# The second expert table: 512 row gathers replaced by two whole reads and a weight matrix built on the chip

**Trace summary.** The page is one execution under the profiler, slowest core; times in us unless marked ns, Lnnn a source line. Parts: engine busy times, 40 slices in busy tenths (PEclk is TensorE's granted clock), DMA queues, the critical chain, the costliest instruction groups (busy, mean ns, idle before and its releaser), DMA issues.

```text
span 2452.3 us, 25155 instructions
## 1 busy us (share of the span) xinstructions
PE 1907.1 (78%) x6530; PEld 1011.2 (41%) x6530; DVE 1448.4 (59%) x3631; ACT 617.2 (25%) x1409; POOL 1294.6 (53%) x1476
## 2 busy tenths in 40 slices
PE   6997887999987987888776776767677666666677
PEld 3543437898885563434332222222222222222222
DVE  2198824787776476455555656546466654665652
ACT  3154301333324321222122211212122122212112
POOL 1100002222220066667677777777777777777774
PEclk9999898999998998999999988998999999998989
DMA  6133335545544299999899999999999999999997
GB/s 215 47 118 123 116 93 136 138 126 140 139 106 165 57 329 360 328 336 367 318 346 366 359 365 340 361 357 329 360 342 356 352 356 337 364 358 337 373 344 264
DMA packets 318280, 657.50 MB, mean 268 GB/s; under 512 B 71776, under 2 KB 172224, under 8 KB 317888
## 3 DMA queue, kind: packets, MB, share of 16 engines
q0 software_dynamic: 150336, 552.67, 60.7%
q1 hardware_dynamic: 167808, 103.36, 14.9%
HBM read 633.40 MB, written 22.54 MB: 267 GB/s over the span
## 4 chain that ended last, share of the span: by engine, by line
PE 31%; issue 19%; DMA 18%; DVE 12%; POOL 7%; another core or an unknown queue 7%; ACT 3%; SPq 2%; POOLq 0%; DVEq 0%; ACTq 0%; PEldq 0%
PE bank L1568 13%; DMA arena<-in_peer_v_dram,arena 12%; POOL arena L1277 7%; PE bank L2048 6%; DMA arena<-in_peer_u_dram,arena 3%; PE bank L1176 2%; DMA arena<-in_w_mod_dram 1%; DVE arena L1550 1%; PE bank L1580 1%; PE bank L989 1%; PE bank L997 1%; PE bank L2050 1%; PE bank L972 1%; PE bank L856 1%
## 5 line engine op out<-in xcount | busy, mean ns | idle before, releaser
L1568 PE MATMUL bank<-arena 128*128 128x512 f32 x2048 | 1035.9, 645 | 384.8 <-DMA arena<-in_peer_v_dram,arena 202.5
L1550 DVE CUSTOM_DVE_ANT_0 arena<-arena 128x1024 f32<-128x1024 f32 x512 | 622.6, 1225 | 406.8 <-DMA arena<-in_peer_u_dram,arena 359.1
L1568 PEld LDWEIGHTS bank<-arena 128*128 128x128 f32 x2048 | 385.3, 202 | 1030.5 <-issue 864.4
L1277 POOL DMA_INDIRECT arena<-in_peer_v_dram,arena x512 | 590.8, 1154 | 242.2 <-issue 124.5
L1277 POOL DMA_INDIRECT arena<-in_peer_u_dram,arena x512 | 565.5, 1104 | 177.1 <-issue 142.3
L1310 ACT ACTIVATE arena<-arena 128x128 f32<-128x128 f32 x512 | 194.5, 399 | 926.8 <-PE bank L1568 513.3
L2048 PE MATMUL bank<-arena 128*128 128x512 f32 x432 | 207.2, 611 | 9.2 <-PEq L400 6.3
L606 POOL TENSOR_TENSOR arena<-arena 64x256 f32<-64x256 f32 x12 | 7.6, 631 | 233.1 <-DMA arena<-tri_scratch 233.1
L2048 PEld LDWEIGHTS bank<-arena 128*128 128x128 f32 x432 | 84.4, 197 | 83.2 <-issue 74.1
L1580 PE MATMUL bank<-arena 128*128 128x384 f32 x256 | 85.1, 489 | 2.9 <-issue 1.6
L1176 PE MATMUL bank<-arena 128*128 128x512 f32 x128 | 58.1, 611 | 12.3 <-DMA arena<-in_w_out_dram 12.3
(11 more groups left out here) (299 smaller groups left out, 2327.1 us busy)
## 6 DMA issues: line engine op xcount, KB each, us to landing
arena<-in_w_mod_dram SPq DMA_DIRECT2D x24, 1024.0 KB, 7.0
arena<-in_peer_wq_dram SPq DMA_DIRECT2D x32, 512.0 KB, 8.1
arena<-in_w_in_dram SPq DMA_DIRECT2D x27, 512.0 KB, 4.1
arena<-kr_scratch SPq DMA_DIRECT2D x96, 128.0 KB, 3.5
arena<-in_peer_u_dram,arena POOLq DMA_INDIRECT x512
arena<-in_peer_v_dram,arena POOLq DMA_INDIRECT x512
bk_scratch<-arena POOLq DMA_DIRECT2D x8, 768.0 KB, 3.7
kr_scratch<-arena POOLq DMA_DIRECT2D x8, 768.0 KB, 5.5
```

Source lines behind the costliest of these rows:

```text
L1277: pool.indirect_dma_start(ring[:, j % RING, :], None, table, bass.IndirectOffsetOnAxis(ap=idx[:, hi % 4, j:j + 1].bitcast(U32), axis=0)).t ...
L1550: nc.vector.tensor_tensor_reduce(u_ring[:, j % RING, :], u_ring[:, j % RING, :], h2cur, 1.0, 0.0, ALU.mult, ALU.add, acts[:, h % 2, j:j + ...
L1568: m = nc.tensor.matmul(PO[h][:, :], diag[:, j % 4], v_ring[:, j % RING, 512 * h:512 * h + 512], start=hp == 0 and j == 0, stop=hp == HEADS ...
```

**Timings so far.**

| what | us |
| --- | --- |
| median of 3 runs | 2448.47 (2446.68 to 2463.05) |
| the profiled execution: its own time, its span | 2454.01, 2452.3 |
| busy TensorE, VectorE, ScalarE, GpSimd | 1907.1, 1448.4, 617.2, 1294.6 |
| queue of the indirect DMAs | 552.67 MB, 60.7% of the engines' span |
| other hardware queue | 103.36 MB, 14.9% |

**Reference program.**

```python
def chunk_fn(hc):                                   # 128 tokens at a time
    q = (hc @ wq).reshape(PEER_CHUNK, PEER_HEADS, 2, D_HALF)
    s = jnp.einsum('chsd,hskd->chsk', q, subkeys)
    vals, idx = lax.top_k(s, PEER_TOPK)             # 16 of 128, twice
    cand = vals[:, :, 0, :, None] + vals[:, :, 1, None, :]
    cand_idx = idx[:, :, 0, :, None] * N_KEYS + idx[:, :, 1, None, :]
    sc, pos = lax.top_k(cand.reshape(...), PEER_TOPK)
    ex = jnp.take_along_axis(cand_idx.reshape(...), pos, axis=-1)
    g = jax.nn.softmax(sc.astype(jnp.float32), axis=-1)
    act = jax.nn.gelu(jnp.einsum('chkd,cd->chk', u[ex], hc), approximate=False)
    return jnp.einsum('chk,chkd->cd', g * act, v[ex])

x = x + gt2 * _rmsnorm(_peer(hx, ...), ng[3])
```

**Modification.** The rows of `v` are not gathered any more. For each tile of tokens a matrix of weights is built: for every pair of keys (i, j) and every token its weight, or zero. For one token it is a product of two one-hot matrices over its 128 chosen experts (8 heads x 16): the first key's, scaled by the weight (VectorE, `first_keys`), and the second key's (ScalarE, `second_keys`). TensorE makes the product, four tokens to a group, and ScalarE moves it (`move_weights`), 32 groups to a tile. The whole table `v` is then read in 128 blocks of 512 KB, each times the weights of two tiles (`expert_rows`): one pass for tiles 0 and 1, another for tiles 2 and 3. The two matrices take 8 MB each, so the scores of tiles 2 and 3 and the residual rows go to DRAM and come back; the `u` ring has 7 buffers, the `v` ring 4. Loops over tiles are written out, and a filler instruction between waits (`apart`) is dropped.

```diff
-RING = 8
+U_RING = 7
+V_RING = 4
+HS = 2 * HEADS
...
+    W_LATER, W_FIRST = KEEP_END, cut.at
+    u_slot, spare = u_home[:U_RING], u_home[U_RING]
+    v_slot = [arena[:, a:a + D] for a in (ROWS_AT + D, ROWS_AT + 2 * D, ARENA - 2048, ARENA - 1024)]
+    weights_of = [arena[:, a:a + KEYS * P].rearrange("p (j t) -> p j t", t=P) for a in (W_FIRST, W_LATER)]
+    hot1 = square_dump5.rearrange("p (g c k) -> p g c k", g=2, k=KEYS)
+    hot2 = spare.rearrange("p (g c k) -> p g c k", g=2, k=KEYS)
...
     def pool5(pool):
         nc.gpsimd.memset(YT, 0.0).then_inc(y_transpose_zeroed, 1)
+        for t in range(NT):
+            pool.wait_ge(norm1_vector, 5 * t + 4)
+            pool.dma_start(x2_dram[t], xn[:, t, :]).then_inc(x2_saved, 16)
...
-    PO = [psum[6], psum[7]]
+    NG = NT * HEADS
+    GROUP = 4
+    NGROUPS = P // GROUP
+    second_v = peer_v[0].rearrange("(i j) d -> j i d", j=KEYS)
+    PO = [[psum[2], psum[3]], [psum[6], psum[7]]]
+    BUILD = [psum[0], psum[1]]
+    TURN = psum[4]
+    BESIDE = {(1, h, j): [(0, 4 * h + n)] for h in range(HEADS) for n, j in enumerate((6, 9, 12, 15) if h == 0 else (3, 7, 11, 15))}
+    for h, js, at in ((0, range(4, NSL), 0), (1, range(NSL), 12), (2, range(4), 28)):
+        BESIDE.update({(2, h, j): [(1, at + n)] for n, j in enumerate(js)})
+    for h, js, at in ((5, range(4, NSL), 0), (6, range(NSL), 12), (7, range(4), 28)):
+        BESIDE.update({(3, h, j): [(2, at + n)] for n, j in enumerate(js)})
+    KEYS_AT = {(1, 0, 3): 0, (2, 0, 3): 1, (3, 5, 3): 2}
+    FINISH_AT = {(3, 4, 4): 0, (3, 4, 10): 1}
     def sync6(sp):
+        def stream(k):
+            for j in range(KEYS):
+                n = KEYS * k + j
+                if n >= V_RING:
+                    sp.wait_ge(expert_rows_used, n + 1 - V_RING)
...
+                sp.dma_start(v_slot[n % V_RING], second_v[j]).then_inc(v_rows[n % V_RING], 16)
...
     def pool6(pool):
-                        gather(1, g - 1, h - 1, j, first)
...
+        for g in range(NG):
+            pool.wait_ge(experts_chosen, g + 1)
             for j in range(NSL):
+                n = NSL * g + j
+                if n >= U_RING:
+                    pool.wait_ge(dots, n + 1 - U_RING)
+                pool.indirect_dma_start(u_slot[n % U_RING], None, peer_u[0], ...).then_inc(u_rows[n % U_RING], 16)
...
     def scalar6(act):
-        def diags(g, hp):
...
+        def second_keys(t, q):
...
+            if n >= 2:
+                act.wait_ge(weights_built, n - 1)
+            for c in range(GROUP):
+                tok = GROUP * q + c
+                i = nc.scalar.activation(hot2[:, n % 2, c], key_row, ACT.Square, bias=minus_key2[:, tok:tok + 1])
+            i.then_inc(second_keys_squared, 1)
+            act.wait_ge(second_keys_squared, n + 1)
+            nc.scalar.activation(hot2[:, n % 2], hot2[:, n % 2], ACT.Relu, bias=1.0, scale=-1.0).then_inc(second_keys_hot, 1)
+        def move_weights(t, q):
...
+            nc.scalar.activation(weights_of[t % 2][:, :, GROUP * q:GROUP * q + GROUP].rearrange("p j c -> p c j"),
+                                 v3(BUILD[n % 2][:, :]), ACT.Identity).then_inc(weights_moved, 1)
+        def beside(t, h, j):
+            if (t, h, j) in KEYS_AT:
+                second_keys(KEYS_AT[t, h, j], 0)
+            for tt, q in BESIDE.get((t, h, j), []):
+                if q + 1 < NGROUPS:
+                    second_keys(tt, q + 1)
+                move_weights(tt, q)
         def finish(t):
+            act.wait_ge(expert_rows_used, KEYS * (t // 2 + 1))
...
+        for g in range(NG):
...
+            for j in range(NSL):
+                if (t, h, j) in FINISH_AT:
+                    finish(FINISH_AT[t, h, j])
+                beside(t, h, j)
+                if j == 10 and g + 1 < NG:
+                    exps(g + 1)
+            act.wait_ge(dots, NSL * (g + 1))
+            nc.scalar.activation(gelu_dot[:, h % 2], acts[:, h % 2], ACT.Gelu).then_inc(gelus, 1)
+        t = NT - 1
+        second_keys(t, 0)
+        for q in range(NGROUPS):
+            if q + 1 < NGROUPS:
+                second_keys(t, q + 1)
+            move_weights(t, q)
...
     def vector6(dve):
+        def first_keys(t, q):
+            n = NGROUPS * t + q
+            if n >= 2:
+                dve.wait_ge(weights_built, n - 1)
+            for c in range(GROUP):
+                tok = GROUP * q + c
+                i = nc.vector.tensor_scalar(hot1[:, n % 2, c], key_row, key1[:, tok:tok + 1], weightT[:, tok:tok + 1],
+                                            ALU.is_equal, ALU.mult)
+            i.then_inc(first_keys_hot, 1)
...
+        for g in range(NG):
+            t, h = g // HEADS, g % HEADS
+            for j in range(NSL):
+                if g + 1 < NG:
                     topk_beside(g + 1, (h + 1) % HEADS, j)
...
+                nc.vector.tensor_tensor_reduce(u_slot[n % U_RING], u_slot[n % U_RING], h2_row(t), 1.0, 0.0, ALU.mult, ALU.add,
+                                               acts[:, h % 2, j:j + 1]).then_inc(dots, 1)
+                if (t, h, j) in FINISH_AT:
+                    finish(FINISH_AT[t, h, j])
+                beside(t, h, j)
...
+        tile_key_columns(t)
+        for q in range(NGROUPS):
+            first_keys(t, q)
+        for t in (NT - 2, NT - 1):
+            finish(t)
     def tensor6(pe):
-        def experts(g, hp, first):
...
+        def build_weights(t):
...
+            for q in range(NGROUPS):
+                n = NGROUPS * t + q
+                pe.wait_ge(first_keys_hot, n + 1)
+                pe.wait_ge(second_keys_hot, n + 1)
...
+                for c in range(GROUP):
+                    m = nc.tensor.matmul(BUILD[n % 2][:, P * c:P * c + P], hot1[:, n % 2, c], hot2[:, n % 2, c], start=True, stop=True)
+                m.then_inc(weights_built, 1)
+        def expert_rows(k):
+            pe.wait_ge(weights_moved, NGROUPS * (2 * k + 2))
...
+            for j in range(KEYS):
+                n = KEYS * k + j
+                pe.wait_ge(v_rows[n % V_RING], 16 * (n // V_RING) + 16)
+                for t in range(2):
+                    for h in range(2):
+                        m = nc.tensor.matmul(PO[t][h][:, :], weights_of[t][:, j], v_slot[n % V_RING][:, 512 * h:512 * h + 512],
+                                             start=j == 0, stop=j == KEYS - 1)
+                m.then_inc(expert_rows_used, 1)
+        for h in range(HEADS):
+            late_scores(h)
+        for k in range(NT // 2):
+            for t in (2 * k, 2 * k + 1):
+                build_weights(t)
+            expert_rows(k)
```

More of the change, by code:

```diff
@@ L225, in _layer @@
+    wo = cut(KT, D)
+    wqA = cut(8, KT, P)
+    W_END = cut.at
+    assert W_FIRST == W_LATER + KEYS * P and W_END == W_FIRST + KEYS * P
     square_dump5 = cut(D)
     stats5 = cut(96)
+    stats5_end = cut.at
     yrw = arena[:, ARENA - 2048:].rearrange("p (a b) -> p a b", b=T)
[L228 to L233, removed]
+    cut = Cut(W_FIRST, W_FIRST + KT * D)
@@ new lines, in _layer @@
+    wq2 = cut(2, KT, P)
+    skT = cut(HS, P)
+    qB = cut(2, 3 * P)
+    h2_late = gate.rearrange("p a b -> p (a b)").rearrange("p (t d) -> p t d", d=D)
+    u_home = [xn[:, i] for i in range(NT)] + [b.rearrange("p a b -> p (a b)")[:, D * i:D * i + D]
+                                              for b in (yconv, bonus) for i in range(2)]
+    u_slot, spare = u_home[:U_RING], u_home[U_RING]
+    ROWS_AT = MOD + 2048 + D
+    v_slot = [arena[:, a:a + D] for a in (ROWS_AT + D, ROWS_AT + 2 * D, ARENA - 2048, ARENA - 1024)]
@@ new lines, in _layer @@
+    weights_of = [arena[:, a:a + KEYS * P].rearrange("p (j t) -> p j t", t=P) for a in (W_FIRST, W_LATER)]
+    hot1 = square_dump5.rearrange("p (g c k) -> p g c k", g=2, k=KEYS)
+    hot2 = spare.rearrange("p (g c k) -> p g c k", g=2, k=KEYS)
+    cut = Cut(KEEP_END - 96 - 3 * 2048 - 16 - 4 - 32 - 4 - (PAIRS + 1) * NPAR - 2 * P)
+    key1 = cut(P)
+    minus_key2 = cut(P)
+    cut = Cut(ROWS_AT, ROWS_AT + D)
+    chosen = cut(2, P)
+    weight = cut(2, P)
+    weightT = cut(P)
+    key_row = cut(KEYS)
@@ L234, in _layer @@
+    chosen_int = cut(P)
+    key1_int = cut(P)
+    cut = Cut(stats5_end, ROWS_AT)
     SCs = cut(2, 2, KEYS)
@@ L377, in _layer @@
     probabilities = sem("probabilities")
-    u_rows = [sem(f"u_rows{i}") for i in range(RING)]
-    v_rows = [sem(f"v_rows{i}") for i in range(RING)]
+    u_rows = [sem(f"u_rows{i}") for i in range(U_RING)]
+    v_rows = [sem(f"v_rows{i}") for i in range(V_RING)]
     dots = sem("dots")
@@ L382, in _layer @@
     expert_weights = sem("expert_weights")
-    weight_diagonals = sem("weight_diagonals")
-    experts_added = sem("experts_added")
-    h2_current = sem("h2_current")
+    x2_saved = sem("x2_saved")
+    scores_saved = sem("scores_saved")
+    scores_reloaded = [sem(f"scores_reloaded{i}") for i in range(2)]
+    tile_turned = sem("tile_turned")
+    tile_keys = sem("tile_keys")
+    first_keys_hot = sem("first_keys_hot")
```

(189 more changed lines are left out.)

113 lines of the change are left out of this document (58 added, 55 removed).

**Forecast.** A chain paced by VectorE's heads: first pass starts at 1,482 us and ends at 1,962, then 12 finish, 142 heads, 100 groups, 480 second pass, 15 finish: about 2,711. Predicted 2,710 us, range 2,580 to 2,830.

**After the run.** Change in run time: +7.1%.

The changed kernel takes 2628.27 us (median, 2625.41 to 2634.58), the kernel before 2455.48 us in the same comparison: 1.0706 times the time before (95% interval 1.0682 to 1.0731). The change makes the kernel slower by 7%. The profiled execution took 2633.38 us, with a span of 2631.8 us.

The account below looks back on a forecast made before the run.

Parts of the forecast that it names:

- the order of the work: Last stage: becomes a chain, the first pass needing tile 1's weights, the second tile 3's, which need every dot product.
- the pass: Each pass over the second table: 512 matmuls, 1,024 instructions, 465 us from the output projection, taken as 480 us.
- the start: First pass begins at 1,482 us: head 18.25 comes 566 us after 865 us, plus 64 one-hot groups.
- the groups at the end: Tile 3's 32 groups with nothing left to overlap, bound by ScalarE: about 3.1 us each, 100 us.
- The first dot product: Start of the last stage: the gathers begin near 865 us, as before, and the heads are counted from there.
- A head: Last stage: one head costs VectorE 27.3 us of busy time, taken as 31 us with waits inside the top-k.
- A one-hot group: Before the first pass: 64 one-hot groups at an estimated 0.8 us each.
- VectorE paces the heads, not the queue: Heads of the last stage: at 31 us a head, VectorE sets the pace, not the queue.
- The prediction's strongest way to the other side: Heads run at the 19.6 us of 16 dot products alone, top-k hidden; chain ends near 2,430 us; no separate chance.
- VectorE's wait for the end of the first pass: VectorE, at head 28.25 by 1,792 us, waits 170 us until the first pass ends at 1,962 us.

**Why the prediction was right.**

- **What decided it, the order of the work, was right.** The prediction said that streaming the table turns an overlapped stage into a chain: heads up to tile 1's weights, a pass that VectorE must see the end of, the last heads, tile 3's weight matrix alone, a second pass alone. The trace has these stretches: 624 us from the first gather, at 869 us, to the first pass, 443 us of pass, 14 us of finish, 140 us of heads, 87 us of groups, 442 us of pass, 13 us of finish. They are the 1,762 us of the stage, against 1,582 us before (from the first gather, at 870 us, to the end).
- **The main cause is the second pass, 442 us of TensorE work with nothing beside it.** One pass serves two tiles, so the second needs the weights of the last tile and cannot begin before the last dot product. The matmul count is what it was (2,048 instructions against the second table in both kernels), but before they ran under the gathers, and the last of them ended 13 us after the last gather had been issued (at 2,443 and 2,430 us). In the changed kernel the last gather is issued at 2,081 us and the last of them ends at 2,619 us. With only 4 of the 128 blocks in each pass the kernel takes 2047.56 us instead of 2628.27, well below the 2455.48 us before; so the stage without the `v` gathers is shorter (1,176 us against 1,582 us) as long as the product with the table is nearly left out, and the passes add 581 us: about 428 us in the second, 110 us of wait at the end of the first, and the rest, some 45 us, in the ten heads that the stream slows (336 us instead of 291).
- **The bytes are not what a pass costs.** With half of the columns left out of the product and all bytes read, the second pass fell from 442 to 225 us (2351.46 us in all). With a sixteenth of the bytes and all products it stayed, and so did the time (2628.67 us). The first pass comes nearer to the limit of transfers: with half of the products it fell only from 443 to 334 us, with TensorE waiting 78 us for rows of the table and the DMA engines full (404 GB/s).
- **The mis-sized term is the pass: 480 us was forecast, 442 measured.** The prediction took 454 ns for a matmul instruction from the output projection (128 in 58.1 us) and raised it for the clock of the stage before, 0.91 to 0.94. In the passes the granted clock was 0.99 and 1.00 and an instruction took 432 ns. The trace before already showed that: 48 of the projection's instructions in a row took 20.81 us, 434 ns each, while the first 16, after a wait of 12.3 us, took 8.78 us, 549 ns each, and raised the mean. Two passes at 38 us each are 76 us of the 82 us between 2,710 and 2,628; of the other terms the start (11 us later) and the groups at the end (13 us less) nearly cancel. The clock before belongs to a TensorE that was idle for 385 us of that stage, half of it for gathered rows; a dense pass has its own. On the clock the Trainium skill's page "TensorE: Matmul & The Clock Gate", Part 1, gives two states, 1.2 and 2.4 GHz; the trace agrees with a granted clock of 0.50 to 0.52 in the stretches of groups and 0.99 to 1.00 in the passes.
- **The start of the first pass was right (1,482 forecast, 1,493 measured) partly by luck, by errors that cancel.** The first dot product starts at 878 us, 13 us after the 865 us that was taken. A head takes less than the 31 us that was taken: the eight of tile 0 take 236 us instead of 248, and the eight of tile 1, with four one-hot groups each, 264 us instead of 274. A one-hot group costs more than the 0.8 us, an estimate that rested on no row: VectorE's four one-hots alone take 1.2 us (156.4 us in 128 groups). The last 2.25 heads, with a group in nearly every slot, took 113 us instead of 95; VectorE was busy 97 us of them and ScalarE 94, so there the groups press as much as the dot products.
- **That VectorE paces the heads, not the queue, is mostly right.** In tile 1 it is busy 255 of 275 us with the queues at 0.77. In tile 0 and beside the first pass the queues are at 0.94 and 1.02, so there both press. The prediction's strongest way to the other side, heads at the 19.6 us of their dot products alone, did not come: heads took 29 us and more on average. (Its end near 2,430 us also needs passes of 465 us; with the prediction's own 480 us it comes to about 2,460 us.) With half of each dot product the time fell by 116 us to 2512.11 us, not by the 271 us of work taken away: a head shrinks only until the gathers set the pace (in tile 0 the queues then stood at 1.03, at 380 GB/s), and the heads beside the first pass end before it in any case.
- **VectorE's wait for the end of the first pass was forecast at 170 us and is 110:** the pass ended 26 us earlier than forecast, and the ten heads beside it, which also began 11 us late, took about 335 instead of 310 us, since stream and gathers share the DMA engines (1.02, 401 GB/s together); with a sixteenth of the stream they took 292 us. Taking the wait away, by moving the finish and tile 2's groups behind the last head, gave 2582.39 us, 46 us less; the groups then stood alone for 85 us. So undoing the wait in this way returns about a quarter of the 173 us lost.
- **The last tile's weight matrix was forecast at 100 us and took 87:** ScalarE's four squares (1.25 us), relu (0.63) and move (1.03) overlap at their ends and give 2.64 us a group, not 3.1. Of the three the prediction had a row for the squares only. ScalarE is busy 83.7 of the 87 us, so it sets the pace there, as forecast.

**What to carry to other kernels.**

A change that moves fewer bytes can still lose if it makes a consumer wait for the last of its producers: before adding up bytes, draw which work can start when, and price what is left alone at the end. Here the same 2,048 matmul instructions went from under the gathers to behind them. The Trainium skill's page "Perfetto Trace Analysis", Optimization Strategy, says that interleaving regimes whose most-contended engines differ may help; this case shows the reverse, one mixed stage parted into regimes, and its price of 442 us in the last. No run here tried an order in which the second pass runs beside the heads, so what that would give is not shown.

**What the runs showed of the hardware.**

- Gathers alone moved 349 to 355 GB/s in the kernel before; gathers and a plain stream of 512 KB blocks together moved 401 GB/s (up to 409 in a slice of the page). The top is the same in both: in slices of 8 to 10 us gathers alone also reached 409 and 410 GB/s, but fell to 204 between, while beside the stream nearly every slice held 400 to 411. The stream kept its pace: TensorE waited 1.1 us in the first pass, all of it for ScalarE at the start, while the dot products waited 56 us for gathered rows. The Trainium skill's page "DMA: Bandwidth & Descriptors", Queues, rings and completion order, says that a DMA engine takes its queues in turn, a packet at a time; a stream that wants 152 GB/s and gets it beside a queue with up to seven gathers waiting fits that.
- TensorE ran at the lower of its two clock levels (0.50 to 0.52) all through the groups, even in the tail, where it shows busy 64 of 87 us in matmuls of 128x128.
- A gather took GpSimd 0.94 us at its shortest and up to 1.99 us. With dot products of half the length (0.69 instead of 1.22 us) the longest was 1.45 us, and the excess over the shortest fell from 1.05 to 0.51 us. The Trainium skill's page "GPSIMD Engine Reference", Key points, says that GpSimd shares its SBUF interfaces with VectorE and contends with instructions of two SBUF inputs, which the dot product is; the two runs fit it, but none took the dot product away altogether. Over the changed kernel the gathers' length cost little: GpSimd is on 5.6% of the chain of the last stage.
